# RMS norm statistics: squared blocks summed on GpSimd (VectorE for the first norm), then one mean matmul in place of eight

## What was changed

Before, each of the eight squared blocks was an operand of its own mean matmul. Now the blocks are added into block 0 as they come, seven adds in a chain (each waits for its square and for the add before), and one mean matmul reads the sum. GpSimd does the adds of norms 1, 2 and 3, VectorE those of the norm ahead of the layers.

```diff
@@ norm ahead of the layers
+            @block.vector
+            def _(dve):
+                for b in range(1, DB):
+                    dve.wait_ge(first_sem["sq"], b + 1)
+                    if b > 1:
+                        dve.wait_ge(first_sem["sum"], b - 1)
+                    dve.tensor_tensor(hT[:, 0, :], hT[:, 0, :], hT[:, b, :], ALU.add).then_inc(first_sem["sum"], 1)
...
-                for b in range(DB):
-                    pe.wait_ge(first_sem["sq"], b + 1)
-                    mm = pe.matmul(bank[0][:, 0:T], c("mean"), hT[:, b, :], start=(b == 0), stop=(b == DB - 1))
-                mm.then_inc(first_sem["ps"], 1)
+                pe.wait_ge(first_sem["sum"], DB - 1)
+                pe.matmul(bank[0][:, 0:T], c("mean"), hT[:, 0, :], start=True, stop=True).then_inc(first_sem["ps"], 1)
@@ GpSimd, in a layer
+                    def sum_of_squares(s):
+                        x = squares[s]
+                        for b in range(1, DB):
+                            pool.wait_ge(S["sq"], DB * (s - 1) + b + 1)
+                            if b > 1:
+                                pool.wait_ge(S["sumsq"], (DB - 1) * (s - 1) + b - 1)
+                            pool.tensor_tensor(x[:, 0, :], x[:, 0, :], x[:, b, :], ALU.add).then_inc(S["sumsq"], 1)
+
+                    sum_of_squares(1)
                     pool.wait_ge(S["lgf_ok"], 1)
...
                     pool.nop().then_inc(S["mixout"], 1)
+                    sum_of_squares(2)
+                    sum_of_squares(3)
@@ TensorE, in a layer
                     def norm(s):
-                        for b in range(DB):
-                            pe.wait_ge(S["sq"], 8 * (s - 1) + b + 1)
-                            mm = pe.matmul(bank[0][:, 0:T], c("mean"), squares[s][:, b, :], start=(b == 0), stop=(b == DB - 1))
-                        mm.then_inc(S["norm_ps"], 1)
+                        pe.wait_ge(S["sumsq"], (DB - 1) * s)
+                        pe.matmul(bank[0][:, 0:T], c("mean"), squares[s][:, 0, :], start=True, stop=True)\
+                          .then_inc(S["norm_ps"], 1)
```

More of the change, by code:

```diff
@@ L321, in program @@
             mh_ps mtc hc rp_ps rp_ok s_ps s_ok ow_ps owc o_ps o_ok gn_ps gn_sq gn_ln gn_rs
-            rot_ps rotd decd fred rtr_ps rtrc sm_ps smd kv_ps rsd ro_ps ro_ok rgate
+            rot_ps rotd decd sumsq rtr_ps rtrc sm_ps smd kv_ps rsd ro_ps ro_ok rgate
             sel_ok fu_ok fl_ok lgf_ok fc_ok vt_ps vtc qd_ok fs_ps fmx fexp fpn ft_ps ftc fo_ps fo_ok
@@ L335, in program @@
         clear_sem = ctx.enter_context(nc.semaphore("zeroed"))
-        first_sem = {n: ctx.enter_context(nc.semaphore("first_" + n)) for n in ("x", "con", "sq", "ps", "ln", "rs")}
+        first_sem = {n: ctx.enter_context(nc.semaphore("first_" + n)) for n in ("x", "con", "sq", "sum", "ps", "ln")}
         first_slot = [ctx.enter_context(nc.semaphore(f"first_slot{p}")) for p in range(RING)]
@@ L373, in _ @@
                 act.wait_ge(first_sem["ln"], 1)
-                act.activation(rs[:], rs[:], ACT.Exp, scale=-0.5).then_inc(first_sem["rs"], 1)
+                act.activation(rs[:], rs[:], ACT.Exp, scale=-0.5).then_inc(first_sem["ln"], 1)
             @block.tensor
```

## What the kernel has to compute

```python
def rmsnorm(x, w):          # mean of x*x over the 1024 features of a token
    return x * rsqrt(mean(x * x) + eps) * w

def layer(x, pe, hist, lw):
    x = x + 0.5 * swiglu(rmsnorm(x, n1), f1g, f1u, f1d)
    z = rmsnorm(x, nm) @ w_in_l
    ...                     # three token mixers on slices of z
    x = x + concat([o_fox, o_rwkv, o_ret]) @ w_out_l
    x = x + 0.5 * swiglu(rmsnorm(x, n2), f2g, f2u, f2d)
    e = rmsnorm(pe @ w_pp, pn)
    return x + sigmoid(x @ w_pg) * e, ...
# after the last layer: rmsnorm(x, norm_final)
```

## The kernel as it stood

| what | value |
|---|---|
| time, median of 3 (lowest to highest) | 1522.43 us (1520.45 to 1531.01) |
| profiled execution, its time and its span | 1523.82 us, 1522.3 us |
| mean granted TensorE clock | 0.961 |
| busy: PE, VectorE, ScalarE, GpSimd | 95%, 54%, 40%, 3% |
| granted clock from 234.4 to 236.5, 239 to 242, 242 to 246, 246 to 254 us (behind norm 1) | 1.00, 0.52, 0.51, 1.00 |
| granted clock from 501.8 to 512 us (behind norm 2) | 1.00 |
| norm ahead of the layers: last square ends, Ln begins | 8.95 us, 12.73 us |
| norm 3, layer 1 of 2: last square ends, table load ends, Ln begins | 762.54, 763.84, 764.55 us |

### Profiler output for the unedited kernel

One profiled execution on the slowest core, in us unless ns is written; L12 is line 12 of the kernel. 1 busy time (PEld: TensorE's weight loads), 2 busy tenths in 40 slices (PEclk: granted clock), 3 DMA queues, 4 the chain that ended last, 5 costly groups with the idle time before them and its releaser, 6 DMA issues. The chain is left out here.

```text
span 1522.3 us, 27433 instructions
## 1 busy us (share of the span) xinstructions
PE 1445.2 (95%) x11332; PEld 1379.8 (91%) x11332; DVE 816.1 (54%) x1250; ACT 612.0 (40%) x905; POOL 38.9 (3%) x65
## 2 busy tenths in 40 slices
PE   7999999998989999999979999999988799999997
PEld 6999998997858899999979999989977498999997
DVE  4555435856465355553655554458474644555545
ACT  4444324742234544432444443347322444444333
POOL 0000000001020000000000000000010200000000
PEclk9999999998978999999989999999989889999999
DMA  7444442442022244444334444334400123444443
GB/s 300 165 164 166 166 166 95 154 142 84 6 71 86 109 166 165 165 166 163 146 116 166 165 166 166 138 112 165 167 32 9 68 111 115 169 172 172 169 159 130
DMA packets 32021, 209.83 MB, mean 138 GB/s; under 512 B 4384, under 2 KB 6064, under 8 KB 7744
## 3 DMA queue, kind: packets, MB, share of 16 engines
q1 hardware_dynamic: 29376, 200.38, 36.3%
q0 software_dynamic: 2560, 8.26, 1.5%
HBM read 204.53 MB, written 4.10 MB: 137 GB/s over the span
## 5 line engine op out<-in xcount | busy, mean ns | idle before, releaser
L837 DVE TENSOR_TENSOR split_w<-wc,split_w 128x2048 fp32r<-128x2048 f32 x140 | 320.5, 2292 | 374.3 <-ACT split_w L521 374.3
L521 ACT ACTIVATE split_w<-wc 128x2048 fp32r<-128x2048 f32 x140 | 268.3, 1917 | 538.2 <-PE bank L1364 339.4
L1358 PE MATMUL bank<-split_x,split_w 128*128 128x288 f32 x2816 | 397.3, 298 | 14.7 <-ACT split_x L527 14.7
L1358 PEld LDWEIGHTS bank<-split_x,split_w 128*128 128x128 f32 x2816 | 384.5, 191 | 19.4 <-ACT split_w L521 12.6
L1381 PE MATMUL bank<-split_x,split_w 128*128 (+1 forms) x2112 | 282.3, 295 | 0.0
L1381 PEld LDWEIGHTS bank<-split_x,split_w 128*128 128x128 f32 x2112 | 281.9, 188 | 0.0
L1364 PE MATMUL bank<-split_x,split_w 128*128 128x288 f32 x1408 | 201.0, 295 | 0.1
L1364 PEld LDWEIGHTS bank<-split_x,split_w 128*128 128x128 f32 x1408 | 191.5, 188 | 0.4 <-DVE split_w L837 0.4
L565 ACT ACTIVATE split_x<-wc 128x1024 fp32r<-128x1024 f32 x62 | 65.3, 1057 | 98.2 <-PE bank L1434 98.2
L1431 PE MATMUL bank<-split_h,split_x 128*128 128x288 f32 x496 | 82.9, 308 | 4.5 <-ACT split_h L570 4.4
L1431 PEld LDWEIGHTS bank<-split_h,split_x 128*128 128x128 f32 x496 | 72.1, 192 | 9.5 <-issue 6.0
(11 more groups left out here) (296 smaller groups left out, 1411.4 us busy)
## 6 DMA issues: line engine op xcount, KB each, us to landing
wc<-wcol SPq DMA_DIRECT2D x174, 1024.0 KB, 4.8
wc<-wfirst SPq DMA_DIRECT2D x12, 1024.0 KB, 5.2
con<-consts_in SPq DMA_DIRECT2D x1, 2294.0 KB, 16.9
arena<-kc_in POOLq DMA_DIRECT2D x8, 256.0 KB, 3.1
arena<-vc_in POOLq DMA_DIRECT2D x2, 1024.0 KB, 5.1
xT<-x_in SPq DMA_DIRECT2D x2, 576.0 KB, 4.2
k_out<-zT POOLq DMA_DIRECT2D x8, 144.0 KB, 2.2
v_out<-zT POOLq DMA_DIRECT2D x8, 144.0 KB, 2.2
```

Of the source, the lines that this page charges most:

```text
L521: act.activation(ws[s % 2][0], wc[:, p % RING, :], ACT.Copy).then_inc(S["cast"], 1)
L837: dve.tensor_tensor(lo, wc[:, (POS_FFN[f] + s) % RING, :], hi, ALU.subtract).then_inc(S["wlo"], 1)
L1358: pe.matmul(o, hi[:, k, cs], x[:, k, :], start=(w == 0 and k == 0), stop=False)
```

## Timing with the edit

Slower: a run takes 0.89% more time than it did.

The changed kernel took 1535.98 us (1535.68 to 1543.48) beside 1522.04 us for the kernel before: 1.0089 times, 95% interval 1.0046 to 1.0131. Measured once more beside other executions of the kernel before (1526.73 us) it took 1530.21 us, 1.0024 times (0.9992 to 1.0056). From here on the two are "the first measurement" and "the second measurement".

The account below looks back on a forecast made before the run. TensorE is busy 95% of the span, but everything waits for the mean matmuls at norms, about 2.9 us four times. The sum, 1522.4 - 2.4 - 1.3 + 1.0, gave about 1519.5 us, 1512 to 1528 in 8 cases of 10.

Parts of the forecast that it names:

- Norm 1 saves 1.2 us, twice: At norm 1 the chain of adds nearly keeps up with the squares, so each of two passes saves about 1.2 us.
- The add of 288 elements: GpSimd's add in the norms, estimated at 0.75 us with semaphore, from 1.43 us taken for 576 elements.
- The matmul was put at 0.55 us: At norm 1, the one mean matmul behind the last add costs 0.55 us.
- Norm 2 loses 0.5 us, because an add waits for a weight split: At norm 2 the last add may wait for VectorE's split, losing 0.3 to 2.5 us; 0.5 counted, twice.
- the unlikely way to the slower side: Over norm 2's projection matmuls the clock halves for 7 us, losing 3.5 us per layer; slower by over 1%: 0.07.
- the 1532 us given for it: Whole-kernel time near 1532 us if the clock halves over norm 2's projection and adds block at norms 2 and 3.
- The norm ahead of the layers saves 1.3 us: At the norm ahead of the layers, replacing the mean matmuls saves about 1.3 us, once.
- Norm 3 counts nothing: At norm 3 a table load hides all but 0.7 us of gain and VectorE runs beside the adds; nothing counted.
- eight matmuls were counted as work on the path: At each norm eight mean matmuls put about 2.9 us on the path, four times; one add and one matmul replace them.
- the 2.7 us that the sum saved: Net saving over all norms: 2.4 at norm 1 and 1.3 ahead of the layers, less 1.0 lost at norm 2.

## Review

### Why the prediction was wrong

The prediction was 1519.5 us (its terms add up to 1519.7), a small gain inside 1%. Measured were 1535.98 us beside 1522.04 (1.0089 times, 1.0046 to 1.0131) and, in a second measurement of the same two kernels, 1.0024 times (0.9992 to 1.0056). Both times lie above the upper end of the stated range, 1528 us, and on the other side of the kernel before than the gain that was forecast.

**Main cause.** While TensorE waits for the adds it idles 3.5 to 4.1 us at each of the norms 1, 2 and 3, and the granted clock falls to half (1.2 of 2.4 GHz). Before the change the eight mean matmuls kept it busy and the clock at full over the same time. In the profile the norms' own stretches cost 7.7 us more than before: 5.0 us from the last square to the Ln over all norms, and 2.7 us in the projection of `pe` behind norm 2 (13.7 and 13.8 us in place of 12.4). With seven matmuls per norm put back that only keep TensorE busy, their results overwritten, the adds as in the change, the projection took 12.4 us again and the stretches cost 2.3 us more than before; that kernel took 1.0016 times the time of the kernel before (0.9991 to 1.0041). So 5.3 of the 7.7 us go with TensorE's idle time and the clock that it loses, and 2.3 stay with the chain of adds. The mean granted clock of whole executions agrees: 0.9505 and 0.954 in the two measurements of the changed kernel (4 and 10 executions), 0.960 in the kernel before, 0.961 with TensorE kept busy (10 executions).

Norm 2 is the place that costs. The change at norm 2 alone took 1.0069 times (1.0038 to 1.0099), the same with TensorE kept busy there 1.0009 (0.9989 to 1.0028), and the changed kernel with norm 2 put back 0.9971 (0.9943 to 0.9998). Right behind norm 2 stand 32 matmul records of the projection, which took 9.26 us in place of 7.92. Behind norms 1 and 3 the clock fell to half before the change too (0.52 from 239 to 242 us, 0.50 from 772 to 776 us).

The Trainium skill, "TensorE: Matmul & The Clock Gate", Part 1, says that TensorE's default state is the throttled one and that activity lifts the throttle. The traces agree: 0.91 granted over the projection with the idle time ahead of it, 1.00 without.

**The steps of the prediction, one by one.** The times are from the end of the last square to the Ln unless another stretch is named.

- *Norm 1 saves 1.2 us, twice.* It lost 1.5 and 1.0 us. Two terms were too small. The add of 288 elements was put at 0.75 us with its semaphore; undisturbed it took 0.79 to 0.81 us, and one began every 0.95 us, more than the 0.80 us between squares, so the chain fell behind; the last two adds met VectorE's casts and splits and took 1.06 and 1.79 us. The matmul was put at 0.55 us; at half clock, after 4.05 us of idle time, it took 1.33 us in layer 1. With TensorE kept busy it took 0.75 us, and norm 1 still lost 0.9 us per layer, to the adds.
- *Norm 2 loses 0.5 us, because an add waits for a weight split.* The mechanism was right: 2.53 us for the last add beside two splits, 0.79 us for the one before. The stretch lost 0.9 and 0.8 us, and 0.5 with TensorE kept busy, as counted. What was missing from the sum is the projection, 1.3 and 1.4 us. The clock over exactly these matmuls was named, but as the unlikely way to the slower side, after some 2 us of idle time, with 7 us at half clock and 3.5 us lost per layer: right place and sign, but TensorE idled 3.6 us, and the clock was half for 3.4 us. It was put at 7%, with blocked adds. That the 1532 us given for it lie near the measured times is luck of the sum: the clock over the projection cost 2.7 us in both layers together, not 7.
- *The norm ahead of the layers saves 1.3 us.* It saved 0.4 (3.36 us in place of 3.78): seven adds of 0.55 us on VectorE ended at 10.9 us, and the matmul took 1.30 us on an engine that had not run before. The 0.4 us are no firm gain: in four profiles of other kernels with this norm unchanged the stretch took 3.42 to 4.94 us.
- *Norm 3 counts nothing.* It lost 0.6 us, twice: the one matmul took 1.30 us, and ScalarE waited 1.3 us for it behind the table load. With TensorE kept busy it lost nothing (1.95 us in place of 2.01).

The step that failed as a whole: eight matmuls were counted as work on the path that one could replace, and the sum put TensorE's idle time at nothing. They were also what kept TensorE's clock up until the next dense matmuls. In place of the 2.7 us that the sum saved, the norms' stretches lost 7.7 us, 5.3 of them with the idle time.

The Trainium skill, "SBUF — State Buffer", section "Who interferes with whom", says that a VectorE instruction with two SBUF inputs contends with a GpSimd instruction that reads SBUF, and that this contention is an exclusive lock. The trace shows both held up: the add grew from 0.79 to 2.53 us, the two splits from 4.48 to 5.31.

**What stays open.** The norms' own 7.7 us are 0.5%, inside both intervals measured for the changed kernel, and the second interval (0.9992 to 1.0056) leaves room for no loss at all. They do not explain all of the first 13.9 us, nor why norm 2 alone cost at least 5.8 us where its stretches show 4.4, nor why the changed kernel with norm 2 put back came out no slower than the kernel before, where its stretches show 3.8 us more. Between the profiles of the kernel before and of the changed kernel in the first measurement the rest lies in the second feed-forward part of layer 2 (241.3 to 246.6 us), where the kernel before ran one matmul in 0.130 us over the first half and the changed one in 0.133 at the same full clock. In the ten such parts profiled in kernels whose TensorE idles at norm 2 (with adds or without) the faster rate never showed (245.4 to 246.6 us); in the ten of kernels that keep it busy there, three came in at 241.3 to 243.1 us, all in layer 2. That points to the idle time, but ten against ten with three hits settles nothing, and a kernel with only idle time at norm 2 (one mean matmul of the last square, no adds) had the slower rate in both layers and took 0.9990 times (0.9970 to 1.0010), where its stretches show 4.2 us, or 0.3%, less: too little to tell.

Much of the spread between profiles lies in the mixers, and goes with the clock there: from the Ln of norm 1 to the last square of norm 2 they took from 262.4 us at a granted clock of 0.93 to 271.4 us at 0.88. That TensorE idles at norm 1 is not seen in it: the eight mixer stages behind such a norm 1 average 268.6 us, the twelve others 268.1.

### What to carry to other kernels

Before taking matmuls off TensorE, look at what runs right behind them: work that fills a wait also holds the granted clock, and if dense matmuls follow, its removal is paid there. How long the wait becomes matters: with 1.0 us of idle time at norm 2 the projection kept the full clock and its 12.4 us, with 3.6 us it did not. To price it, put matmuls back that only keep the engine busy; that separates the idle time and its clock from the chain of work which the change made longer. A chain of adds on GpSimd has to be priced from adds of the same size, each with its semaphore, and beside what VectorE does at that moment.

### What the runs showed of the hardware

- The same loop ran at two steady rates at full granted clock: 771 and 752 matmuls of 128x128 by 288 in 100 us, in layer 2 and layer 1 of one execution of the kernel before (241.3 and 246.2 us for the stage). No edit here is shown to choose between them.
- GpSimd and VectorE hold each other up: an add 0.79 us alone, 2.53 beside two weight splits; two splits 4.48 us alone, 5.31 beside one add; the two casts of norm 1 0.89 us alone, 1.80 beside the adds.
- A single float32 mean matmul (two records) took 0.75 us at full clock, and 1.30 to 1.33 us where the clock was half throughout, after 3.5 to 4.1 us of idle time.
